# Transposed tokens, rms at the evictions, and value units chunk by chunk in an eight-core encoder layer

**Profile.** One profiled execution on the slowest core, in us unless ns is written; L12 is line 12 of the kernel. 1 busy time (PEld: TensorE's weight loads), 2 busy tenths in 40 slices (PEclk: granted clock), 3 DMA queues, 4 the chain that ended last, 5 costly groups with the idle time before them and its releaser, 6 DMA issues.

```text
span 414.8 us, 5021 instructions; the slowest of 8 cores (398.4 to 414.8 us)
## 1 busy us (share of the span) xinstructions
PE 285.5 (69%) x1892; PEld 159.9 (39%) x1892; DVE 215.7 (52%) x548; ACT 104.0 (25%) x234; POOL 128.0 (31%) x102
## 2 busy tenths in 40 slices
PE   5899969499999999998984718541534343333565
PEld 2687447376667788754532101100001000000222
DVE  1872584156554444012738997449844544544542
ACT  4740304213545641012114221121102300000023
POOL 3020331846335500000450725451542432421000
PEclk9999988678877888888875555555555555555779
DMA  6969879921231237969799999999999999999960
GB/s 195 249 179 308 269 158 239 400 84 52 77 125 52 47 156 277 283 256 307 239 290 328 342 344 338 347 338 344 336 316 339 342 347 340 344 330 341 339 203 27
DMA packets 21161, 106.06 MB, mean 256 GB/s; under 512 B 3409, under 2 KB 4177, under 8 KB 12434
## 3 DMA queue, kind: packets, MB, share of 16 engines
q0 software_dynamic: 9360, 67.11, 47.9%
q1 hardware_dynamic: 11778, 38.64, 29.8%
HBM read 105.46 MB, written 1.46 MB: 258 GB/s over the span
## 4 chain that ended last, share of the span: by engine, by line
DMA 39%; PE 38%; issue 11%; DVE 7%; POOL 4%; ACT 1%; SPq 0%; POOLq 0%; DVEq 0%; ACTq 0%
DMA turned_ring<-in_experts,idx 21%; DMA query_ring<-in_experts,idx 17%; PE banks L746 7%; PE banks L585 4%; PE banks L589 4%; PE banks L586 4%; PE banks L579 3%; PE banks L581 2%; PE banks L580 2%; PE banks L649 2%; PE banks L902 2%; POOL w_lo L479 2%; DMA w_raw<-in_w_blocks 2%; PE banks L659 1%; POOL turned_ring L520 1%
## 5 line engine op out<-in xcount | busy, mean ns | idle before, releaser
L520 POOL DMA_INDIRECT first_ring<-in_experts,idx x30 | 33.9, 1130 | 104.1 <-DVE idx L1489 52.8
L902 PE MATMUL banks<-first_ring,spread 128*32 128x256 f32 x240 | 31.1, 610 | 45.1 <-DVE spread L1551 45.0
L1541 DVE CUSTOM_DVE_ANT_0 first_ring<-x_dup,first_ring 128x1024 f32<-128x1024 f32 x30 | 36.6, 1223 | 27.6 <-DMA first_ring<-in_experts,idx 27.6
L479 POOL TENSOR_TENSOR w_lo<-w_raw,w_hi 128x1024 fp32r<-128x1024 f32 x12 | 28.8, 2407 | 62.4 <-ACT w_hi L921 62.4
L902 PE MATMUL banks<-turned_ring,spread 128*32 128x256 f32 x192 | 24.9, 616 | 31.6 <-DVE spread L1551 31.6
L1074 ACT ACTIVATE act_z<-z 128x1 f32<-128x1 f32 x64 | 12.8, 202 | 131.4 <-DVE z L1541 131.3
L1541 DVE CUSTOM_DVE_ANT_0 turned_ring<-x_dup,turned_ring 128x1024 f32<-128x1024 f32 x24 | 29.3, 1222 | 26.6 <-DMA turned_ring<-in_experts,idx 26.6
L520 POOL DMA_INDIRECT turned_ring<-in_experts,idx x23 | 27.1, 1180 | 30.7 <-PE banks L902 21.7
L902 PEld LDWEIGHTS banks<-first_ring,spread 128*32 128x32 f32 x240 | 5.9, 137 | 68.8 <-DVE spread L1551 68.1
L579 PE MATMUL banks<-nT_hi,w_hi 128*128 128x512 f32 x64 | 30.7, 479 | 0.0
L585 PE MATMUL banks<-w_hi,nT_hi 128*128 128x512 f32 x64 | 28.5, 445 | 2.3 <-POOLq L487 2.3
(11 more groups left out here) (219 smaller groups left out, 512.0 us busy)
## 6 DMA issues: line engine op xcount, KB each, us to landing
w_raw<-in_w_blocks SPq DMA_DIRECT2D x16, 512.0 KB, 7.2
wq_sb<-in_w_q SPq DMA_DIRECT2D x4, 1024.0 KB, 9.3
w_o<-in_w_out SPq DMA_DIRECT2D x2, 2048.0 KB, 22.7
w_query<-in_w_query SPq DMA_DIRECT2D x2, 2048.0 KB, 7.7
w_query_late<-in_w_query SPq DMA_DIRECT2D x2, 2048.0 KB, 10.5
w_g_early<-in_w_gate SPq DMA_DIRECT2D x1, 2560.0 KB, 18.9
rel_bias<-rel_skew SPq DMA_DIRECT2D x2, 1024.0 KB
x_sb<-in_x SPq DMA_DIRECT2D x3, 512.0 KB, 8.1
```

The lines of the kernel that those rows point to most:

```text
L479: nc.gpsimd.tensor_tensor(w_lo[:, s, :], w_raw[:, b % RAW_RING, :], w_hi[:, s, :].bitcast(F32), ALU.subtract).then_inc(lo_made, 1)
L520: nc.gpsimd.indirect_dma_start(out=gathered_rows(j, 0, 2 * D), out_offset=None, in_=experts, in_offset=bass.IndirectOffsetOnAxis(ap=idx[:, ...
L902: t = nc.tensor.matmul(banks[quarter(r), Y_BANKS[j // GROUP_PICKS], 0:QUARTER_D], spread[:, j % 2, :], gathered_rows(j, D + r * QUARTER_D, ...
L1541: nc.vector.tensor_tensor_reduce(out=rows_in, in0=x_dup[j // GROUP_PICKS][:], in1=rows_in, scale=1.0, scalar=0.0, op0=ALU.mult, op1=ALU.ad ...
```

**Timings so far.**

| | before |
|---|---|
| median of 3 runs | 410.92 us (408.63 to 413.96) |
| span of the profiled execution, slowest core (core 2) | 414.8 us, granted clock 0.703 |
| spans of the other cores | 398.4 to 414.1 us |
| TensorE matmul busy | 285.5 us (69%) |
| VectorE / ScalarE / GpSimd busy | 215.7 / 104.0 / 128.0 us |
| DMA | 106.06 MB, mean 256 GB/s |

**Task.**

```
n  = x * rsqrt(mean(x*x) + 1e-6) * mix_norm              # 512 x 1024
q_f,k_f,v_f,f_logit,q_d,k_d,v_d = split(n @ w_in)         # 512 + 8 + ... columns
q_f,k_f,q_d,k_d = rms_norm over heads of 64 (fox) or halves of 32 (diff)
C  = cumsum(log_sigmoid(f_logit + b_f))
fox:  softmax(q_f k_f / 8 + C[t] - C[s], causal) @ v_f
diff: (softmax(q1 k1 + bias) - lam * softmax(q2 k2 + bias)) @ v_d, rms per head
h  = x + concat(fox, diff) @ w_out
h += PEER(rms_norm(h))       # 8 heads, top 16 of 128 x 128 experts: gathered rows
h += sigmoid(rms_norm(h) @ w_gate) * (p @ w_ple)
```

**Patch.** The tokens also come transposed from DRAM (`x_t`). ACT multiplies a chunk by the gain into `nT_hi`, DVE makes `nT_lo`; the rms is left out there. The plain tokens are still loaded, behind the transposed ones, for the sums of squares alone. The value and query evictions multiply by `rstd`; the forget logits are multiplied by a row of it; the keys, which are normalised per head, keep their scale, and their mean of squares gets EPS times the token's mean by one more matmul per pair. The four fox value units are filled together, chunk by chunk, over four banks, each chunk followed by its part of the forget gates. The queries move behind the first key unit, the distances into it. POOL adds the mask one pair later. `w_out` is loaded in four parts in place of two, at the same place behind the queries, and `sub_keys` behind the last key mean.

```diff
 sync (loads)
-                sp.dma_start(mix_gain[:], mix_row)
-                sp.dma_start(x_sb[:, 0, 0:HALF_D], x[0:P, 0:HALF_D])
-                sp.dma_start(x_sb[:, 0, HALF_D:D], x[0:P, HALF_D:D])
-                sp.dma_start(con[:, IDENT:IDENT + P], consts[:, IDENT:IDENT + P])
-                load_block(0)
+                sp.dma_start(col[:, MIX_G:], cols[:, MIX_G:]).then_inc(gain_in, 16)
+                for k in range(2):
+                    load_turned(k, k, k + 1)
+                    sp.dma_start(w_raw[:, 0, k * 512:(k + 1) * 512],
+                                 w_blocks[0][:, k * 512:(k + 1) * 512]).then_inc(half_in[k], 16)
+                sp.dma_start(w_f[:].rearrange("p c n -> p (c n)"), w_forget).then_inc(wf_in, 16)
+                load_turned(2, 2, 4)
                 load_block(1)
-                load_tokens(1)
+                load_turned(3, 4, 6)
                 load_block(2)
+                load_turned(4, 6, 8)
                 load_block(3)
-                load_tokens(2)
-                load_tokens(3)
...
+                for i in range(TILES):
+                    sp.dma_start(x_sb[:, i, :], x[i * P:(i + 1) * P, :]).then_inc(x_in[i], 16)
...
                 load_block(K_BLOCK)
-                sp.wait_ge(turned, 2 * TILES)
-                for k in range(4):
-                    sp.dma_start(wq_sb[:, 2 * k:2 * k + 2, :], ...)
-                for b in range(K_BLOCK + 1, K_BLOCK + 4):
-                    load_block(b)
+                sp.wait_ge(n_lo, CHUNKS)
+                sp.wait_ge(n_own_ready, 1)
+                for k in range(2):
+                    load_query_weights(k)
+                load_block(K_BLOCK + 1)
+                sp.wait_ge(x_sq, TILES)
+                for k in range(2, 4):
+                    load_query_weights(k)
                 sp.wait_ge(rel_out, 2)
                 sp.dma_start(rel_rows, rel_sb[:]).then_inc(rel_moved, 16)
+                load_block(K_BLOCK + 2)
...
                 sp.dma_start(copies, rows).then_inc(rel_moved, 16)
+                load_block(K_BLOCK + 3)
...
                 sp.wait_ge(q_ps, 1)
-                for k in range(2):
-                    half = slice(k * CHUNKS // 2, (k + 1) * CHUNKS // 2)
-                    sp.dma_start(w_o[:, half, :], ...)
+                for k in range(4):
+                    load_out_weights(k)
                 for b in range(K_BLOCK + 5, BLOCKS):
                     load_block(b)
-                    if b == 12:
-                        sp.wait_ge(s_done, PAIRS)
-                        sp.dma_start(sk[:]..., sub_keys)
+                sp.wait_ge(k_mean, 2 * PAIRS)
+                sp.dma_start(sk[:]..., sub_keys)
 gpsimd
                 for n in range(2 * PAIRS):
                     pool.wait_ge(k_squared, 2 * n + 2)
                     nc.gpsimd.tensor_tensor(k_lo[:], k_sq[:], k_hi[:].bitcast(F32), ALU.subtract).then_inc(k_low, 1)
-                    if n < PAIRS:
-                        if n == 0:
+                    if 1 <= n <= PAIRS:
+                        if n == 1:
                             pool.wait_ge(rel_moved, 64)
                             pool.wait_ge(mask_in, 32)
-                        heads = rel_bias[:, 2 * n:2 * n + 2, :]
+                        heads = rel_bias[:, 2 * n - 2:2 * n, :]
 tensor
+                def value_chunk(c):
+                    b, s = c // 2, slice(c % 2 * 512, (c % 2 + 1) * 512)
+                    hi, lo = w_hi[:, slot(b), s], w_lo[:, slot(b), s]
+                    def product(i, tokens, weight, first, last):
+                        return nc.tensor.matmul(banks[:, VF_BANKS[i], :], tokens[:, c, i * P:(i + 1) * P], weight,
+                                                start=first, stop=last)
+                    pe.wait_ge(n_hi, c + 1)
+                    pe.wait_ge(hi_made, c + 1 if c < 2 else b + 2)
+                    if c < CHUNKS - 1:
+                        for i in range(TILES):
+                            product(i, nT_hi, hi, c == 0, False)
+                        pe.wait_ge(n_lo, c + 1)
+                        for i in range(TILES):
+                            product(i, nT_lo, hi, False, False)
+                        pe.wait_ge(dve_lo_made, c + 1 if c < 2 else b + 2)
+                        for i in range(TILES):
+                            t = product(i, nT_hi, lo, False, False)
+                        if c % 2:
+                            t.then_inc(vf_part, 1)
+                        return
...
+                def turn_means():
+                    pe.wait_ge(ones_ready, 1)
+                    pe.wait_ge(mean_turn, TILES)
+                    for i in range(TILES):
+                        t = nc.tensor.matmul(banks[:, ROW_BANK, i * P:(i + 1) * P], ones[:], mean_diag[:, i, :],
+                                             start=True, stop=True)
+                    t.then_inc(mean_rows, 1)
                 def key_means(n):
...
+                    nc.tensor.matmul(banks[:, MEAN_BANK, :], head_hot[OWN:P, 0, :], c_rows[OWN:P, :], start=True,
+                                     stop=False)
                     pe.wait_ge(k_low, n + 1)
-                    nc.tensor.matmul(banks[:, MEAN_BANK, :], mean, k_hi[:], start=True, stop=False)
+                    nc.tensor.matmul(banks[:, MEAN_BANK, :], mean, k_hi[:], start=False, stop=False)
                 def queries():
-                    pe.wait_ge(n_own_ready, 2)
+                    pe.wait_ge(n_own_ready, 1)
+                    pe.wait_ge(rel_out, 2)
...
-                for i in range(1, TILES):
-                    after(*((0, 3), (1, 2), (1, 5))[i - 1], turn_tokens, i)
-                after(3, 4, distances)
-                after(K_UNIT, 2, own_forget)
-                after(K_UNIT + 1, 1, turn_queries)
+                after(K_UNIT, 1, turn_means)
+                after(K_UNIT, 3, distances)
+                after(K_UNIT, 7, queries)
+                after(K_UNIT, 7, own_forget)
+                after(K_UNIT, 7, key_means, 0)
+                after(K_UNIT + 1, 7, turn_queries)
                 for n in range(2 * PAIRS):
                     u = K_UNIT + n
-                    after(u + 1, 3, key_means, n)
-                    after(u + 2, 0 if n < PAIRS else SCORE_AT, pair_scores, n)
-                    after(u + 2, 5 if n < PAIRS else TURN_AT, turn_weights, n)
+                    if n:
+                        after(u + 1, 3, key_means, n)
+                    after(u + 2, (0 if n else 2) if n < PAIRS else SCORE_AT, pair_scores, n)
+                    after(u + 2, (5 if n else 7) if n < PAIRS else TURN_AT, turn_weights, n)
...
-                pe.wait_ge(ident_in, 16)
-                turn_tokens(0)
-                for u in range(UNITS):
-                    if u == K_UNIT:
-                        forget_gates()
-                        queries()
+                for c in range(CHUNKS):
+                    value_chunk(c)
+                    forget_chunk(c)
+                for u in range(K_UNIT, UNITS):
 scalar
+                def token_high(c):
+                    act.wait_ge(xt_in[c if c < 2 else c // 2 + 1], 16)
...
+                    nc.scalar.activation(nT_hi[:, c, :], x_raw[:, c, :], ACT.Copy,
+                                         scale=col[:, MIX_G + c:MIX_G + c + 1]).then_inc(n_hi, 1)
 vector
+                def token_low(c):
+                    dve.wait_ge(n_hi, c + 1)
+                    nc.vector.scalar_tensor_tensor(out=nT_lo[:, c, :], in0=x_raw[:, c, :],
+                                                   scalar=col[:, MIX_G + c:MIX_G + c + 1],
+                                                   in1=nT_hi[:, c, :].bitcast(F32), op0=ALU.mult,
+                                                   op1=ALU.subtract).then_inc(n_lo, 1)
                 def value_out(t, u):
...
-                    nc.vector.tensor_copy(v_sb[:, t % TILES, :], banks[:, PROJ_BANK + u % 2, :])
+                    nc.vector.tensor_scalar(v_sb[:, t % TILES, :], banks[:, bank, :], rstd[:, t % TILES:t % TILES + 1],
+                                            None, ALU.mult).then_inc(v_out, 1)
```

More of the change, by code:

```diff
@@ L276, in layer @@
         wq_in = [sem(f"wq_in{k}") for k in range(4)]
-        wo_in = [sem(f"wo_in{k}") for k in range(2)]
+        wo_in = [sem(f"wo_in{k}") for k in range(4)]
         wquery_in = [sem(f"wquery_in{k}") for k in range(STEPS)]
@@ L346, in tiles_of, with low_made, slot_free @@
             return 1 if n < PAIRS else 2
[L348 to L353, removed]
+        def low_made(engine, b):
+            if b in DVE_BLOCKS:
+                engine.wait_ge(dve_lo_made, b + 2)
+            else:
+                engine.wait_ge(lo_made, b - K_BLOCK + 1)
+        def slot_free(engine, b):
+            if b < K_BLOCK - 1:
+                engine.wait_ge(vf_part, b + 1)
+            else:
+                engine.wait_ge(proj_done, TILES if b < K_BLOCK else K_UNIT + b - K_BLOCK + 1)
         def quarter(r):
```

(132 more changed lines are left out.)

333 lines of the change are left out of this document (135 added, 198 removed).

**Forecast.** TensorE's order of work was taken to set the time up to about 180 us, with DMA-rate gathers behind it. 18 us gained at the second key mean, less givebacks, made net about 12 us: 398 us likeliest, 390 to 407.

**Effect.** Change in run time: +3.8%.

The changed kernel took 425.76 us (median of 4 runs, 424.06 to 427.94) against 409.77 us (408.29 to 413.96) for the kernel before on the same chip: ratio 1.0381, interval 1.0302 to 1.046, slower. The profiled execution took 427.94 us; its slowest core (core 6) spans 426.1 us.

A forecast was written before the change was run, and what follows sets the result against it.

The forecast's parts named there:

- TensorE's order of work: Up to about 180 us it sets the time; second pair's key mean, at 79.76 us before, was to come 18 us earlier.
- gave 6 us back: Given back: POOL's relative-bias wait about 3 us, seven more EPS products 2 us, an earlier falling clock 1 to 2 us.
- The start: First value product at 8 us, 3.2 us per chunk, values ending at about 34: 9 to 10 us gained.
- The queries: Behind the first key unit: w_q complete only at about 44, so the queries, taking 7.09 us, end at 50.
- The 3.73 us wait of TensorE for the forget chain: The chain runs beneath the queries, so this wait and the half-clock products behind it, 0.43 us apart, go.
- the second key unit ends at 57 and the second key mean comes at 62: After the queries: 18 us earlier than before, part of it the 5.96 us wait for POOL.
- POOL's bias wait: POOL's wait for the relative bias moves one pair later rather than vanishing, costing about 3 us.
- over 2%: Outcome chances for the whole kernel: faster by over 2% 0.70, within 2% 0.23, slower 0.07.
- The EPS products: Seven more of these products on TensorE cost 2 us.
- The lead itself: TensorE's gain at the second pair's key mean, inside the third key unit before: 18 us, reaching 62 us.
- a clock that falls earlier because TensorE has fewer rests, 1 to 2 us: TensorE's granted clock drops sooner as its pauses shrink, giving back 1 to 2 us.
- a lead that TensorE's order has at the gathers: Gathers behind TensorE's order, after about 180 us, run at the rate of DMA whenever they begin.

**Why the prediction was wrong.**

The forecast was 398 us, faster, from a sum that put TensorE's order of work 18 us ahead at the second pair's key mean and gave 6 us back; measured was 425.76 us against 409.77, ratio 1.0381. Between the 12 us that it expected to gain and the 16 us lost lie 28 us: 10.5 of them are the places of three weight blocks in the load queue, about 7 are a lead that was overrated even with those blocks early, and the remaining 10 show only in the first comparison, most of them with the clock of the cores.

**The start was right.** The first value product was put at 8 us and came at 8.65; a chunk of 12 value and 2 forget products was put at 3.2 us and took 3.17 (17.29 to 20.46), never starved by its loads. The values ended at 36.3 us in place of the 34 forecast, since the first chunk took 5.4 us; before they had ended at 43.58. The Trainium skill, "TensorE: Matmul & The Clock Gate", section "Wait — 56ns, not 53.3ns?", gives 426.7 ns from start to start for 512 columns at 1.2 GHz and 215.7 ns at 2.4 GHz; the trace has 0.43 us at 1.2 GHz and 0.23 us at 2.4 GHz, in agreement at the low level and a little above it at the high one.

**The queries were 4.4 us late, for another reason than named.** They were forecast to end at 50 behind the query weights; they started at 47.03 us and ended near 54.4. The relative rows, which they wait for, left VectorE only at 46.8 us, behind the EPS rows and the forget sums in its order. The 3.73 us wait of TensorE for the forget chain (the sums behind the forget gates), which was to go, was 0.89 us here on the slowest core; but with blocks 6 and 7 loaded early it was 3.3 us on every core.

**The step that failed: "the second key unit ends at 57 and the second key mean comes at 62", with only 3 us given back later for POOL's bias wait.** The second key mean came at 79.56 us. The forecast looked at when TensorE's inputs could be computed and did not walk the new load queue beyond the query weights. The changed order issues weight block 7 right behind the 1.1 MB DRAM-to-DRAM skewed copy of the relative bias, where the kernel before had it ahead of that copy. Block 9 kept its place behind the skewed reads and 4 MB of `w_out`, but was issued at 74.64 us in place of 61.45. All of them share the one queue of the sync engine. Block 7 was cast at 67.37 us after 14.49 us of idling on ScalarE. The first pair's key inverse and the query inverse, which need no weight at all, stand behind that cast in ScalarE's program and ran only at 68.3 to 70 us, and TensorE waited 8.00 us for the turned queries. Block 9 was cast at 97.30 us, 22.7 us after its issue, and TensorE waited another 4.68 us; in the kernel before its cast waited for no load. The Trainium skill, "DMA: Bandwidth & Descriptors", section "Queues, rings and completion order", says that on each DMA engine descriptors are consumed in ring order; the trace agrees: blocks issued behind 1.1 and 4 MB landed 18 to 23 us after their issue, where the median from issue to landing before was 7.2 us.

**The load queue is the main cause at equal clock, shown by moving the loads.** In a comparison where nearly all cores of both kernels were granted about 0.76 of the TensorE clock, the changed kernel took 413.99 us against 408.18 (ratio 1.0137, 1.0101 to 1.0174: slower, but within 2%). With blocks 6 and 7 issued ahead of the relative rows, as before the change, and block 9 ahead of `w_out`, a place it never had, and nothing else touched, it took 403.52 us (0.9871, 0.9838 to 0.9903). So these places cost the changed kernel 10.5 us and turned a gain of 4.7 us into a loss of 5.8. Even the gain is within 2%, where over 2% was given the best chance. Moving block 9 alone gave 6.3 us (411.31 to 405.03 us); moving blocks 6 and 7 alone left the cores at 402.6 us on average where the changed kernel's stood at 406.1 in a later comparison on the same chip.

**The other part of the 16 us goes with the clock of the cores, and neither kernel has the low clock on every occasion.** In the first comparison 26 of 32 core spans of the changed kernel were granted about 0.70 and took 420.9 us, against 411.4 us for the six near 0.75; the kernel before had 413.5 and 402.1 us at the two levels. On two later occasions none of the changed kernel's 96 core spans was low; on one of them the kernel before had a low pair of cores in each of 11 runs and the changed kernel came out ahead, 411.31 against 418.49 us. The forecast had no term for this: a low pair's cores take 9 to 11 us longer. What decides which runs get one isn't settled. The changed kernel had low pairs in all four of its first runs, that did not come back, and only one run of the kernel before there has its cores' clocks.

**The EPS products** were forecast to cost 2 us; with both moves, the cores took 396.2 us (those near 0.76) without these products against 395.8 with them, so nothing.

**The lead itself was overrated, not its worth at the end.** With both moves the second key mean still came at 73.1 us and not at 62 (means over the eight cores of one execution, at equal clock): 9.8 us ahead of the kernel before beside it, in place of 18. What stood between on its slowest core was the queries' end at 54.3 in place of 50, the 3.30 us wait for the forget chain, and products 0.43 us apart behind that wait, which the forecast had let go together with it. POOL's bias wait, put at 3 us one pair later, was 2.96 us there. From the fourth key mean to the eighth another 3 us went (a lead of 9.9 became 6.9), 2.3 of them between the fifth and the sixth (12.6 us against 10.3), where products of core 0 start 0.43 us apart and those of the kernel before 0.23. That agrees in size with the forecast's "a clock that falls earlier because TensorE has fewer rests, 1 to 2 us"; no run shows that fewer rests are the reason. The first gather was issued about 6.7 us earlier and the cores ended 5.5 us earlier, with a gather stage of 215.9 us against 214.7: a lead that TensorE's order has at the gathers reaches the end nearly whole, as forecast.

**What to carry to other kernels.**

When a change moves compute forward, walk the load queue of the new order issue by issue, with bytes ahead of each: here 512 KB behind a slow copy or 4 MB landed 18 to 23 us after its issue, and the engine that casts it held back everything behind the cast in its program. A load that was in time before can be late at its old place, once what stands ahead of it in the queue is issued later. Give loads that feed the critical order a place ahead of loads needed much later. And compare eight-core times at equal granted clock per core before giving a cause to a difference of 2 or 3%: here the same two kernels stood at 1.038, 0.983 (411.31 to 418.49, clocks mixed) and 1.014.

**What the runs showed of the hardware.**

Pairs of neighbouring cores share a level of the granted clock, and from none to all four pairs were low in a run. Two cores of the kernel before in its first profiled execution, one stretch (us of PE, PEld, DVE, ACT, POOL busy; then granted clock, DMA share, GB/s), core 2 and then core 4:

```profile
120.00:140.00 20.00, 19.56 (x75) 14.95 (x75) 9.41 (x27) 11.78 (x20) 8.63 (x5) 0.76 0.09 27
```

```profile
120.00:140.00 20.00, 19.46 (x94) 14.68 (x93) 12.43 (x29) 14.04 (x25) 13.11 (x6) 1.00 0.18 52
```

On core 2 the granted clock averages 0.74 to 0.81 in every stretch from 80 to 165 us, and is 0.81 where TensorE runs without pauses (141 to 142 us, for one): under the 2.4 GHz of core 4 and over 1.2 GHz. Products of 512 columns then follow each other every 0.26 us, between the 0.23 and the 0.43 us of those two levels.

The skewed copy (1152 KB from DRAM to DRAM) kept the DMA engines busy without moving much: in the changed kernel (55 to 60 us, core 6) 117 GB/s at a DMA share of 0.96. From its issue to that of the reads behind it took 9.0 to 15.0 us over the cores of the kernel before, 14.8 to 20.1 us in the changed kernel, with block 7 issued right behind it, and 10.0 to 16.2 us with blocks 6 and 7 moved ahead. So its length depends on what is beside it, but differs by 6 us among the cores of one execution as well, and no run here shows why.
